# The second norm's sixteen blocks: scaled and weighted on VectorE, turned by DMA instead of TensorE

**Profile.** How to read it: one execution, slowest core, us unless ns; L and a number is a source line. 1 busy time by engine, 2 the same in 40 slices (tenths; PEclk the granted TensorE clock), 3 DMA queues, 4 the chain that set the end, 5 groups by cost and what they waited for, 6 DMA issues and landing times.

```text
span 699.6 us, 11587 instructions; the slowest of 8 cores (696.1 to 699.6 us)
## 1 busy us (share of the span) xinstructions
PE 675.2 (97%) x3704; PEld 322.3 (46%) x3704; DVE 446.3 (64%) x595; ACT 323.7 (46%) x631; POOL 190.1 (27%) x286
## 2 busy tenths in 40 slices
PE   2999899999999999999999999999999999999996
PEld 1454445444455445444444444444444444444442
DVE  4496857866656988888886132247777777733233
ACT  4364646454377666656655120125545545422112
POOL 3278302305101453543433000003434242320000
PEclk9999999999999999999999999999999999999999
DMA  8998636042986988864346033225444533002421
GB/s 189 199 212 226 186 135 214 0 162 90 172 271 183 154 148 140 151 107 89 60 68 121 6 135 121 101 110 106 76 78 73 86 65 61 1 3 88 145 99 61
DMA packets 23064, 82.08 MB, mean 117 GB/s; under 512 B 2955, under 2 KB 3467, under 8 KB 22749
## 3 DMA queue, kind: packets, MB, share of 16 engines
q0 software_dynamic: 9504, 35.26, 30.2%
q1 hardware_dynamic: 13357, 45.81, 19.4%
q10 hardware_dynamic: 144, 0.26, 0.1%
HBM read 98.19 MB, written 18.40 MB: 167 GB/s over the span
## 4 chain that ended last, share of the span: by engine, by line
PE 89%; DMA 9%; ACT 1%; POOL 0%; issue 0%; SPq 0%; DVE 0%; DVEq 0%; ACTq 0%; POOLq 0%
PE PS L322 53%; PE PS L404 30%; DMA slots<-w_str 5%; DMA regX<-xp 4%; PE PS L453 2%; PE PS L335 2%; PE PS L486 1%; POOL slots L1103 0%; PE PS L380 0%; SPq L1286 0%; ACT hbuf L556 0%; ACT hbuf L769 0%; ACT slots L780 0%; DVE slots L1048 0%; DVE regY L859 0%
## 5 line engine op out<-in xcount | busy, mean ns | idle before, releaser
L322 PE MATMUL PS<-h2T,slots 128*128 128x512 bf16 x1408 | 307.9, 379 | 0.0
L322 PEld LDWEIGHTS PS<-h2T,slots 128*128 128x128 bf16 x1408 | 136.2, 98 | 160.5
L715 ACT ACTIVATE regZ<-PS,cst_sb 128x1024 f32<-128x1024 f32 x88 | 106.0, 1204 | 124.0 <-PE PS L322 123.7
L993 DVE SCALAR_TENSOR_TENSOR regZ<-PS,cst_sb,regZ 128x1024 f32<-128x1024 f32 x88 | 112.9, 1283 | 51.0 <-ACT regZ L726 19.4
L404 PE MATMUL PS<-regY,regX 128*128 128x512 bf16 x660 | 144.6, 379 | 0.0
L1240 POOL TENSOR_TENSOR regX<-regZ 128x1024 bf16<-128x1024 f32 x44 | 87.7, 1993 | 190.2 <-ACT regZ L731 190.2
L322 PE MATMUL PS<-regY,slots 128*128 128x512 bf16 x512 | 116.8, 384 | 1.5 <-DVE regY L838 1.5
L998 DVE SCALAR_TENSOR_TENSOR regZ<-PS,cst_sb,regZ 128x1024 f32<-128x1024 f32 x88 | 113.0, 1284 | 6.7 <-DVE regZ L993 0.4
L404 PEld LDWEIGHTS PS<-regY,regX 128*128 128x128 bf16 x660 | 64.6, 98 | 79.5
L322 PEld LDWEIGHTS PS<-regY,slots 128*128 128x128 bf16 x512 | 49.5, 99 | 58.0 <-issue 4.5
L556 ACT ACTIVATE hbuf<-slots 128x1024 bf16<-128x1024 f32 x15 | 15.9, 1057 | 118.6 <-DVE slots L1032 118.6
(11 more groups left out here) (121 smaller groups left out, 486.3 us busy)
## 6 DMA issues: line engine op xcount, KB each, us to landing
slots<-w_str POOLq DMA_DIRECT2D x52, 512.0 KB, 6.4
regX<-xp SPq DMA_DIRECT2D x32, 512.0 KB, 5.0
x1d<-regX SPq DMA_DIRECT2D x16, 512.0 KB, 2.9
slots<-x1d SPq DMA_DIRECT2D x16, 512.0 KB, 3.3
yp<-slots SPq DMA_DIRECT2D x15, 512.0 KB, 2.8
regY<-w_down POOLq DMA_DIRECT2D x11, 512.0 KB, 7.1
regX<-w_out POOLq DMA_DIRECT2D x2, 1024.0 KB, 20.5
stf_sb<-st_ffn SPq DMA_DIRECT2D x1, 704.0 KB, 6.0
```

The costliest lines, as they stand in the source:

```text
L322: ins = e.matmul(out, lhsT=w[:, k, half * 128:(half + 1) * 128], rhs=rhsT[:, k, cols], start=k == 0, stop=k == 7)
L715: e.activation(out=t[:, h, 2:1026], in_=unit(where("up", H, j, h)), func=AF.Identity, scale=cc(C_FW + 3 * c), bias=cc(C_FB + c)).then_inc( ...
L993: e.scalar_tensor_tensor(out=t[:, h, 1:1025], in0=unit(u), scalar=cc(C_FW + 3 * c + 1), in1=t[:, h, 1:1025], op0=ALU.mult, op1=ALU.add).th ...
```

**Starting point.**

- time, median of 3: 701.72 us (700.24 to 702.81)
- profiled execution, its own time: 701.29 us
- its span, slowest core: 699.6 us (cores 696.1 to 699.6)
- PE busy: 675.2 us, 97%
- DVE busy: 446.3 us, 64%
- ACT busy: 323.7 us, 46%
- POOL busy: 190.1 us, 27%
- chain that ended last: PE 89%, DMA 9%, ACT 1%
- `L335` PE transposes, `hbuf` blocks: x168, busy 14.8 us
- `L335` PE transposes, `regZ` blocks: x104, busy 7.4 us
- loads `regX<-xp` on SPq, 512 KB: x32, 5.0 us from issue to landing
- stores `x1d<-regX` on SPq, 512 KB: x16, 2.9 us from issue to landing

**Reference program.**

```python
def _rmsnorm(x, g):
    y = xf * lax.rsqrt(jnp.mean(xf * xf, axis=-1, keepdims=True) + EPS)
    return y * g

h = _rmsnorm(x, norm_mix);  proj = h @ w_in            # first norm, -> u | gb | gc | v
a = einsum(pooled_mean(u) - u, w_pool) * pool_scale
b = gb * causal_dwconv3(gc * v)
x = x + concat(a, b) @ w_out
h = _rmsnorm(x, norm_ffn);  up = h @ w_up              # second norm
upc = causal_dwconv3(up) + bias
x = x + (silu(gate) * val) @ w_down
y = _rmsnorm(x, norm_final)
```

**Change tried.** The second norm of the 16 prompt blocks (names `h0_0` to `h3_3`) is written anew. ScalarE still makes the sum of squares and the root; VectorE takes the reciprocal and then, in one operation, multiplies the block by the inverse root (one per row) and by a row of the weight that a new DMA has spread over all 128 partitions (`gffn_sb`, 512 KB). SyncE issues one transposing DMA a block, 128x1024 bf16 from SBUF to SBUF, straight into `h2T`. The buffers of normed blocks are a ring of three up to block 8 and a ring of six from block 9 on. The first norm, and the second norm of the short sequences, stay as they were. Apart from that, `w_pool` is transposed after pair 1 and scaled at the head of pair 2.

```diff
-        HB = [regZ[:, 5132:5644].bitcast(BF16), regZ[:, 5644:6156].bitcast(BF16), hbuf[3][:]]
+        HB = [regZ[:, 5132:5644].bitcast(BF16), regZ[:, 5644:6156].bitcast(BF16), hbuf[3][:]] + [hbuf[i][:] for i in range(3)]
+        gffn_sb = regZ[:, 4108:5132]
...
+        def ring_h(n):
+            return n % 3 if n < 9 else (n - 6) % 6
...
 # TensorE, in_proj
                     if t == 1:
-                        if p == 2:
+                        if p == 1:
                             turn_pool()
...
-                    if t >= 2 and p < 2:
-                        turn(f"h{t - 2}_{p + 2}", 6 + p)
...
 # TensorE, out_proj
-                    if i >= 2:
-                        turn(f"h{t}_{i - 2}", 6 + i % 2)
-                    elif t == 3:
-                        turn(f"h2_{i + 2}", 6 + i % 2)
...
 # TensorE, up_proj
                                 if j == 0 and half == 0:
-                                    e.wait_ge(*turned(f"h{t}_{q}"))
+                                    e.wait_ge(*l_turn[ring_h(4 * t + q)](f"h{t}_{q}"))
...
-                    if H == 0 and j < 2:
-                        turn(f"h3_{j + 2}", 6)
...
 # ScalarE, stats
+                elif name[0] == "h" and seq(name) >= 3:
+                    q = seq(name)
+                    before = [m for m in range(q) if ring_h(m) == ring_h(q)]
+                    if before:
+                        e.wait_ge(*l_turn[ring_h(q)](f"h{before[-1] // 4}_{before[-1] % 4}"))
+                    else:
+                        e.wait_ge(*turned_ps("x3_3"))
...
 # ScalarE, norm_h
                 stats(name, added("o", t, i))
-                e.wait_ge(*inverted(name))
-                e.activation(out=normed(name), in_=source(name), func=AF.Copy,
-                             scale=rs_all[:, NO[name]:NO[name] + 1]).then_inc(*h_scaled.now(name))
...
 # VectorE
+            def weigh(name):
+                n = NO[name]
+                invert(name)
+                e.wait_ge(*inverted(name))
+                if name == "h0_0":
+                    e.wait_ge(*l_gffn())
+                e.scalar_tensor_tensor(out=normed(name), in0=source(name), scalar=rs_all[:, n:n + 1], in1=gffn_sb,
+                                       op0=ALU.mult, op1=ALU.mult).then_inc(*h_scaled.now(name))
...
             def out_proj(t):
                 for i in range(4):
                     add_out(t, i)
-                    if i >= 2:
-                        turn(f"h{t}_{i - 2}")
-                    elif t == 3:
-                        turn(f"h2_{i + 2}")
-                    invert(f"h{t}_{i}")
+                    if t == 3 and i == 0:
+                        weigh("h2_3")
+                    elif i > 0:
+                        weigh(f"h{t}_{i - 1}")
...
+                if t != 2:
+                    weigh(f"h{t}_3")
...
 # SyncE
+            def turn(t, i):
+                n = 4 * t + i
+                name = f"h{t}_{i}"
+                if n == 0:
+                    e.wait_ge(*d_new_s(0))
+                e.wait_ge(*h_scaled(name))
+                e.dma_start_transpose(out=h2T[:, :, n * 128:(n + 1) * 128], in_=HB[ring_h(n)]).then_inc(*l_turn[ring_h(n)].now(name))
...
             for t in range(4):
                 for i in range(4):
                     spill(t, i)
+                    if i > 0:
+                        turn(t, i - 1)
                     if t < 3 and i > 0:
                         load_xr(t + 1, i - 1)
+                turn(t, 3)
                 if t < 3:
                     load_xr(t + 1, 3)
```

More of the change, by code:

```diff
@@ L84, in build_nc @@
     gfin = din("gfin", [128, D])
+    gffn = din("gffn", [128, D])
     st_pool = din("st_pool", [128, 4 * NSEQ * 15])
@@ L206, in build_nc @@
         o += 128
-        assert o <= 5132
+        assert o <= 4108
+        gffn_sb = regZ[:, 4108:5132]
         PS = es.enter_context(nc.psum_tensor("PS", [128, 8, TW], F32))
@@ L221, in sub @@
             return PS[:, 7, k * NSM:(k + 1) * NSM]
-        l_cst, l_xs, l_xs2, l_stp, l_stc, l_stf, l_gfin, l_wpool, l_wout0, l_wout1, l_wdown = (
-            sig(n, 16) for n in ("l_cst", "l_xs", "l_xs2", "l_stp", "l_stc", "l_stf", "l_gfin", "l_wpool",
+        l_cst, l_xs, l_xs2, l_stp, l_stc, l_stf, l_gfin, l_gffn, l_wpool, l_wout0, l_wout1, l_wdown = (
+            sig(n, 16) for n in ("l_cst", "l_xs", "l_xs2", "l_stp", "l_stc", "l_stf", "l_gfin", "l_gffn", "l_wpool",
                                  "l_wout0", "l_wout1", "l_wdown"))
@@ L229, in build_nc @@
         l_xr = [sig(f"l_xr{i}", 16) for i in range(4)]
+        l_turn = [sig(f"l_turn{i}", 16) for i in range(6)]
         l_xd = [sig(f"l_xd{i}", 16) for i in range(NXD)]
@@ L238, in build_nc @@
                              "down_mm", "down_sm"))
-        squared, rooted, h_scaled, um_new, us_new, usave_m, u_head, u_new, usave = (
-            sig(n) for n in ("squared", "rooted", "h_scaled", "um_new", "us_new", "usave_m", "u_head", "u_new", "usave"))
+        squared, rooted, um_new, us_new, usave_m, u_head, u_new, usave = (
+            sig(n) for n in ("squared", "rooted", "um_new", "us_new", "usave_m", "u_head", "u_new", "usave"))
         gcs_new, cvsave_m, gc_new, cv_head, cvsave, conv0, conv0_s, wp_new, folded = (
@@ L245, in build_nc @@
             sig(n) for n in ("partial", "finished_act", "f_head", "f_tap0", "f_saved", "f_silu", "x3_new", "f_tap0_s", "f_silu_s"))
-        inverted, scaled, turned, xcv_new, cv_new, conv1, conv2, conv1_s, conv2_s, b_new, b_new_s = (
-            sig(n) for n in ("inverted", "scaled", "turned", "xcv_new", "cv_new", "conv1", "conv2", "conv1_s",
+        inverted, scaled, h_scaled, turned, xcv_new, cv_new, conv1, conv2, conv1_s, conv2_s, b_new, b_new_s = (
+            sig(n) for n in ("inverted", "scaled", "h_scaled", "turned", "xcv_new", "cv_new", "conv1", "conv2", "conv1_s",
                              "conv2_s", "b_new", "b_new_s"))
@@ L296, in normed @@
             n = seq(name)
-            return {"x": hbuf[3 if n == 3 else n % 3][:], "h": HB[n % 3], "y": hbuf[n % 2][:]}[name[0]]
+            return {"x": hbuf[3 if n == 3 else n % 3][:], "h": HB[ring_h(n)], "y": hbuf[n % 2][:]}[name[0]]
+        def ring_h(n):
+            return n % 3 if n < 9 else (n - 6) % 6
         def ahead(t, i):
@@ L330, in turn @@
                 placed[("turn", name)] = b
-                e.wait_ge(*(h_scaled if name[0] == "h" and name != "hs" else scaled)(name))
+                e.wait_ge(*scaled(name))
                 if ("turn", b) in emptied:
@@ L540, in stats @@
                     e.wait_ge(*turned_ps("x0s"))
-                elif name[0] in "xh" and name not in ("x0s", "x0_3") and seq(name) >= 3:
+                elif name[0] == "x" and name not in ("x0s", "x0_3") and seq(name) >= 3:
                     m = seq(name) - 3
-                    e.wait_ge(*turned_ps(f"{name[0]}{m // 4}_{m % 4}"))
+                    e.wait_ge(*turned_ps(f"x{m // 4}_{m % 4}"))
+                elif name[0] == "h" and seq(name) >= 3:
[5 more added lines that the diff above has]
+                        e.wait_ge(*turned_ps("x3_3"))
                 elif name[0] == "y" and name != "ys":
@@ L654, in in_proj @@
                 for p, pair in enumerate(PAIRS):
+                    if t == 1 and p == 2:
+                        wp_scaled()
                     if t < 3 and p in XSTAT[t]:
@@ L661, in in_proj @@
                     if t == 1:
-                        if p == 2:
-                            wp_scaled()
-                        elif 3 <= p <= 6:
+                        if 3 <= p <= 6:
                             fold(p - 3)
@@ L709, in tap0 @@
                     elif q == 2:
-                        e.wait_ge(*turned_ps("h3_3"))
+                        e.wait_ge(*h_scaled("h3_3"))
+                        for n in range(4 * NST):
+                            if ring_h(n) < 2 and all(ring_h(m) != ring_h(n) for m in range(n + 1, 4 * NST)):
+                                e.wait_ge(*l_turn[ring_h(n)](f"h{n // 4}_{n % 4}"))
                     else:
@@ L755, in down_proj @@
             def down_proj(H):
+                if H == 0:
+                    for n in range(4 * NST - 6, 4 * NST):
+                        e.wait_ge(*l_turn[ring_h(n)](f"h{n // 4}_{n % 4}"))
                 for i in range(8 - H):
@@ L828, in turn @@
                     t, i = int(name[1]), int(name[3])
[L829 to L836, removed]
+                    to = hT[t % 2][:, :, i * 128:(i + 1) * 128]
+                    if t >= 2 and i == 0:
+                        e.wait_ge(*in_mm(t - 2, "gb", 3))
                 e.wait_ge(*turned_ps(name))
@@ L934, in in_proj @@
                         gate(t, p)
-                    if t >= 2 and p < 2:
-                        turn(f"h{t - 2}_{p + 2}")
                     if t < 3 and p in XTURN[t]:
@@ L1004, in up_proj @@
                         small_taps(0)
-                    if H == 0 and j in (1, 2):
-                        turn(f"h3_{j + 1}")
```

(4 more changed lines are left out.)

**After the run.** Faster: a run takes 0.97% less time than it did.

The changed kernel takes 694.46 us (694.33 to 695.57, four runs) against 701.87 us before, also four runs: the medians are 7.4 us apart. The ratio over the runs is 0.9903, 95% interval 0.9889 to 0.9916; the quotient of the two medians, 0.9894, lies inside it. The profiled execution took 694.38 us, its slowest core 692.8 us.

What follows compares the result with a forecast made beforehand. The prediction took TensorE to bound the kernel where the change acts. 6.2 us for 16 turned blocks plus 2.4 us for the pooling weight made 8.6 us off 701.7, giving 693.1 us; likeliest 693, range 690 to 700 us.

Steps and rivals of the forecast that it cites:

- TensorE bounds the kernel, so what leaves its stream counts in full: Last two output projections into first up projection: TensorE always busy, so removed work shortens the kernel by its own length.
- A turned block (eight transposes) costs TensorE 0.39 us: Output projections: blocks start 3.90 us apart with eight transposes, 3.51 us each without; 16 turned blocks give 6.2 us.
- Turning the pooling weight one pair earlier takes away the 2.4 us that the first fold waits for ScalarE: First fold (pooling weight group times its rows of `w_out`): the earlier turn should remove its 2.4 us wait for ScalarE.
- VectorE swaps a turn of 1.2 us for a multiply of 1.3, ScalarE gets lighter: Second norm, per block: VectorE loses about 1.2 us, gains about 1.3 us, with 16 of 30 us busy; ScalarE gets lighter.
- The transposing DMAs are not waited for, and the late residual load is hidden: Last output projection: results not needed soon; tile 3's fourth residual load lands near 210 to 214 us, hidden by PSUM rotation.
- The strongest way to the other side: Last output projection: DMAs holding 8 us or more stall TensorE 15 us or more, about 708 us; slower given 0.11.

**Why the prediction was right, and where two of its terms were off.**

The prediction was 693 us, in a range of 690 to 700; measured were 694.46 us. The direction and the range held, but two terms were wrong in opposite ways: one was 1.0 us too small, the other 2.4 us that never came. That 693 lies within 1.5 us of the measured time is in part luck, as the first error covers some of the second.

**The main cause.** The gain is TensorE's own time for 128 transposes, 16 groups of eight at 0.45 us, 7.2 us. From the first output projection to the last matmul each core took 601.7 us before and 594.5 after, a difference of 7.2. With the changed kernel as it is, but TensorE made to issue 128 transposes whose results nobody reads, that stretch took 603.0 us (7.2 us and one wait of about 1.3 us of that kernel's own) and the kernel 704.06 us, with nothing of the gain left. A shorter way of a block through ScalarE and VectorE was there in that run too and gave nothing.

**TensorE bounds the kernel, so what leaves its stream counts in full.** This held. Over the last two output projections it was busy in every microsecond before, and 29.84 of 30 us after.

**A turned block (eight transposes) costs TensorE 0.39 us.** The step that was mis-sized: it measures 0.45. The step took 3.90 us from start to start of two blocks with a turn between, which is right, and subtracted a third of 10.52 us for three blocks without one. But 10.52 us is a duration that includes the end of the last matmul, when the next could already have started; the chain of what ended last, of the kernel before (start, us, what), gives 10.36 us for those three blocks, 3.45 each:

```profile
183.66 10.36 PE PS L404 x48
194.02 0.45 PE PS L335 x8
194.47 3.45 PE PS L404 x16
```

3.90 − 3.45 is 0.45, and 16 of them are 7.2 us, not 6.2. One section of the Trainium skill, "TensorE: Matmul & The Clock Gate", Back-to-back issue gap, gives N/2.4 + 2.5 ns at the full clock, for a matmul of N columns taken by itself. By that rule, as an estimate, eight transposes of 128 columns take 0.447 us and 16 matmuls of 512 columns 3.453 us. The chain agrees to the hundredth, 0.45 and 3.45 us; of the same section's figures for a sustained stream, 81 and 131 ns, neither is what this case shows (0.45/8 is 56 ns and 3.45/16 is 216 ns).

**Turning the pooling weight one pair earlier takes away the 2.4 us that the first fold waits for ScalarE.** This step failed. The wait did go away, and nothing was gained: this move alone, on the kernel before, took 702.53 us against 702.30, a ratio of 1.0007 (0.9996 to 1.0017). Two things were wrong with it. First, 2.4 us was one core in one execution; on the other seven cores the same wait was 0 to 1.3 us. Second, the wait was slack in front of another chain. The first output projection starts some 22 us after ScalarE's sum of squares of the next tile's second block, on which VectorE's order up to its gate of pair 3 depends (its multiply of that pair's product), and the gate frees the PSUM unit that the second fold takes. Scaling `w_pool` (1.12 us on ScalarE) used to run behind that sum and now runs ahead of it: the sum starts 4.0 us after the first block's on every core, where it was 3.0 on six of the eight. So the first fold starts earlier and the second waits for the gate instead, 0.4 to 1.5 us. With only ScalarE's order put back, in the changed kernel, the stretch from the first fold to the output projection was 17.1 us on seven of eight cores instead of 18.2 to 19.2, and the kernel took 695.03 us, no different from 694.46.

What stays open is the sign of the little that the move does. Alone it made the mean span of the cores 0.5 us longer (699.4 against 698.9); in the changed kernel it was 0.5 us shorter with the move than without (691.9 against 692.4, four runs each). By the timed runs neither is clear of noise. That the sum of squares of the second block sets the start of the output projection rests on the steady 22 us, on VectorE's idle 3 us ahead of it and on the order of the instructions; no run moved that sum alone.

**VectorE swaps a turn of 1.2 us for a multiply of 1.3, ScalarE gets lighter.** This held: 1.28 us for the multiply, 446.3 us busy before and 449.5 after on VectorE, 323.7 and 305.1 on ScalarE. Neither moved the end.

**The transposing DMAs are not waited for, and the late residual load is hidden.** This held, with less in hand than it seems. The fourth residual load of tile 3 was forecast to be issued just after 204 us and to land between 210 and 214, with its add due near 212. It was issued at 203.65 and its add was due earlier, near 207.8, as the whole stage had moved up (TensorE's last output block ends at 207.65 in the chain of what ended last); VectorE waited 2.16 us for the third load and 0.41 us more for the fourth, and started that add at 208.85. TensorE, with three PSUM units in rotation, has no wait there.

**The strongest way to the other side: a transposing DMA that holds SyncE or the DMA engines for 8 us or more.** It did not come; the 8 us stood on no row. The issue held SyncE for 1.2 to 3.0 us, and from issue to landing it took 5.6 us in the median, 3.0 to 12.1 at the extremes. The readers come far later: the last transposing DMA that the first up projection reads was issued at 158.8 us and that projection starts at 207.5, and what was issued up to 215 us is read behind the first down projection, which starts at 370.6.

**What to carry to other kernels.**

Where one engine is busy without a gap, price what leaves it by starts or by the chain of what ended last, never by a row's duration that includes a pipeline's tail. A single wait on the slowest core is not a gain in waiting: look at the same wait on all cores, and ask which chain ends just behind it, since work moved forward on an in-order engine delays whatever it is moved ahead of. A transposing DMA was a good exchange for TensorE's transposes here, where its result is needed a stage later or more; count its issue time on the queue's engine and what stands behind it there.

**What the runs showed of the hardware.**

The transposing DMA of 128x1024 bf16 from SBUF to SBUF moves in small packets: packets under 512 B went from 2955 to 19867 with 16 such DMAs (about 1,000 each), and the stores and loads of the same queue went from 2.9 to 5.5 us and from 5.0 to 6.3 us in the median. Its issue on SyncE, and its landing, in the changed kernel:

```profile
L1320 SPq DMA_TRANSPOSE h2T<-regZ x8: 1241/1727/2857, 101.4 to 209.4; - x8
L1320 SPq DMA_TRANSPOSE h2T<-hbuf x8: 1233/1788/3037, 111.7 to 214.5; - x8
...
DMA to landing us min/median/max: 3.0/5.6/12.1
```

The numbers are shortest, median and longest in ns, then the first and last start.

A wait of TensorE can cost more than itself. On the core of the kernel before whose first fold waited 2.4 us, the windows behind it show the granted clock:

```profile
70.00:73.00 3.00, 0.62 (x4) 0.13 (x2) 3.00 (x4) 1.45 (x5) 2.71 (x3) 0.97 0.99 341
73.00:76.00 3.00, 3.00 (x14) 1.54 (x13) 2.90 (x4) 2.42 (x5) 2.62 (x3) 0.50 1.04 265
76.00:80.00 4.00, 4.00 (x20) 1.76 (x18) 3.51 (x6) 1.02 (x4) 1.04 (x1) 0.97 0.37 109
```

After a stretch in which TensorE was busy 0.62 of 3 us, the clock was at 0.50, the lower level of 1.2 GHz, for the next 3 us. That core needed 18.5 us from the first fold to the output projection, the others of that kernel, at 1.00, 17.1: 1.4 us on top of the 2.4. The same shows on one core in each of the two experiments that scale the weight behind pair 2's work (waits of 2.0 and 1.9 us, clock 0.69 to 0.85 in those stretches, 18.6 and 18.8 us). But the length of the wait alone does not decide it: with only ScalarE's place put back another core had the longest such wait of all, 2.8 us, with TensorE busy 0.37 us from 70 to 73, and its clock stayed at 1.00 and its stretch at 17.1 us. In the changed kernel's profiled slowest core the second fold's wait of 1.3 us left the clock at 1.00:

```profile
76.00:80.00 4.00, 2.61 (x12) 1.06 (x12) 3.98 (x6) 1.09 (x5) 2.78 (x3) 1.00 1.01 394
80.00:90.00 10.00, 9.89 (x57) 4.90 (x57) 8.10 (x13) 6.05 (x15) 0.00 (x0) 1.00 0.33 104
```
